# Taking the low parts of two turned tiles off VectorE: TensorE subtracts in PSUM, ScalarE copies out

## The chip, the cores and the metric

One core of one Trainium2 chip runs the whole layer. The metric is the device time of one execution in microseconds (us), smaller is better. Three executions of the kernel before took 1425.87, 1427.84 and 2563.96 us, with the median at 1427.84 us.

## What is computed

One layer of a decoder: norm, three kinds of attention, an output projection, and then a mixture of experts over 512 tokens of width 1024, with a final norm. Only the mixture of experts matters here:

```
logits = xf @ w_router + b_router              # 512 tokens, 32 experts, the best 4 of each token
gu   = xe @ w_gu[e] + b_gu[e]                  # 1024 x 2048 weights of each expert
gate = minimum(gu[..., 0::2], 7); up = clip(gu[..., 1::2], -7, 7)
act  = (up + 1) * (gate * sigmoid(1.702 * gate))
y    = act @ w_dn[e] + b_dn[e]                 # 1024 x 1024 weights
out[token] += gate_of_token * y
```

All is float32. TensorE multiplies in a rounded float32 format ("fp32r"), so the kernel splits each operand in a high part (rounded) and a low part (the rest), and adds two or three products: high times high, high times low, and low times high.

## The kernel before, in words

The rows of each expert stand in blocks: a wide block has 128 rows, a narrow one up to 64. There are 33 blocks here, numbered 0 to 32. From block 1 to 28 narrow and wide ones alternate in 14 pairs; the rest are wide. Each block needs twelve halves of weights of 1 MB: eight of gate-and-up (one slice of 128 of the inner dimension each), four of down (two slices each).

A half goes through three engines. SyncE's queue loads it into one of six raw buffers, and may reuse a buffer when VectorE has done with it (`lo_ready`). ScalarE copies it, rounded, to one of four slots of `w_hi` (`hi_m`, line 645). It may overwrite a slot when TensorE has used the half four before (`half_used`). VectorE subtracts, and writes the rest to `w_lo` (`lo_m`, line 1004). TensorE waits for it and multiplies.

Software pipelining is written out by hand, one function of each engine for each kind of step: `wide_after_wide`, `wide_after_narrow` and `narrow_after_wide`. Step b does the gate-and-up of block b and then the down of block b-1. In a step TensorE does gate-and-up slices 0 to 7, with the activations of the block before turned after slice 2 (`turn_acts`, eight transposes of 128 columns into the two PSUM banks 6 and 7), adds the bias, turns the gathered rows of the next block (`turn_rows`, into the same two banks) and does the four down halves. A wide block takes three products for each tile of 128x512. A narrow one takes two, as its high rows and its low rows stand side by side in one 128-column operand (64 columns each, in `hx` or `ha`). A third matmul group then adds the low rows' result to the high rows' (the fold): ScalarE copies the whole result out (`low_of_gate_up` line 820, `low_of_down` line 825), and TensorE adds its lower half shifted up (`fold_gate_up` line 1838, `fold_down` line 1846). Step b with b even is `wide_after_narrow` (gate-and-up wide, down narrow), b odd is `narrow_after_wide` (gate-and-up narrow, down wide).

The turned rows in banks 6 and 7 are split in the same manner: ScalarE copies the high part to `hx` or `ha` (`turn_x` line 799, `turn_act` line 804, and the narrow ones lines 809 and 814); VectorE then reads the bank again and subtracts, for the low part in `lx` or `la` (lines 1356 and 1361), or in the other 64 columns of `hx` or `ha` (lines 1367 and 1373). TensorE waits for the low rows (`xlo_ready`) ahead of gate-and-up slice 0, and for the low activations (`alo_ready`) ahead of `turn_rows`.

Each engine takes its instructions in the order written. Halves are called here by the number of `hi_m(GU + i)` and `lo_m(GU + i)` in a step: 4 to 7 are its gate-and-up slices 4 to 7, 8 to 11 its down halves, 12 to 15 the gate-and-up slices 0 to 3 of the next step. On VectorE, `clamp` (lines 1384 and 1386) needs the finished gate-and-up sums, and `activate` (line 1394) needs ScalarE's `sigmoid` (line 838). On ScalarE, `y_out_folded` (line 831) and `y_out` (line 845) write the finished rows, which GpSimd scatters to DRAM (line 610); GpSimd also gathers the next rows (line 587).

Of the kernel before, what the change touches and what calls it, by code (L numbers as in the profile page):

```python
# [104 lines left out]
def hymba_layer(nc, x, mem, attn_norm_g, mem_norm_g, w_in, diff_lambda_qk, diff_subln_g, w_mem_kv,  # L105
# [21 lines left out]
    with ExitStack() as ctx:  # L127
# [155 lines left out]
        ha, la = (R[:, i * D:(i + 1) * D].rearrange("p (k s) -> p k s", k=KT) for i in (2, 3))  # L283
        ones_r = R[:, 7 * D + P:7 * D + 2 * P]
# [36 lines left out]
        x_kept = sem("x_kept")  # L321
        ones_ready, bias_saved, bias_now_in = sem("ones_ready"), sem("bias_saved"), sem("bias_now_in")
# [312 lines left out]
        def _(a):  # L635
# [180 lines left out]

            def low_of_gate_up(n):
# [83 lines left out]
            def wide_after_narrow(b, narrow_next):  # L901
# [5 lines left out]
                for i in range(7, 12):  # L907
# [7 lines left out]
                for i in range(12, 16):  # L915
# [3 lines left out]
            def narrow_after_wide(b, folded):  # L919

                hi_m(GU + 4, b)
                if folded is not None:
                    y_out_folded(folded, column(b - 2), b * 16)
                hi_m(GU + 5, b)
# [3 lines left out]
                for i in range(7, 11):  # L928
# [7 lines left out]
                for i in range(13, 16):  # L936
# [39 lines left out]
        def _(v):  # L976
# [393 lines left out]
            def turn_act_narrow(q, n):  # L1370
                v.wait_ge(ahi_ready, n)
                high = ha[:, 4 * q:4 * q + 4, 0:NARROW_ROWS]
                v.tensor_tensor(ha[:, 4 * q:4 * q + 4, NARROW_ROWS:P], turned_rows[:, 4 * q:4 * q + 4, 0:NARROW_ROWS],
                                high.bitcast(F32), ALU.subtract).then_inc(alo_ready, 1)

# [65 lines left out]
            def wide_after_narrow(b, narrow_next):  # L1441
# [3 lines left out]
                turn_act_narrow(0, b * 2)  # L1445
                turn_act_narrow(1, b * 2 + 1)
# [4 lines left out]
                for q in range(2):  # L1451
                    if narrow_next:
                        turn_x_narrow(q, b * 2 + (3 + q))
                    else:
                        turn_x(q, b * 2 + (3 + q))
# [4 lines left out]
            def narrow_after_wide(b, folded):  # L1460
# [3 lines left out]
                turn_act(0, b * 2)  # L1464
                turn_act(1, b * 2 + 1)
                for i in range(7, 12):
                    lo_m(GU + i, b)
                turn_x(0, b * 2 + 3)
                turn_x(1, b * 2 + 4)
# [7 lines left out]
            with v.Fori(1, NARROW) as n:  # L1477
                wide_after_narrow(n * 2, True)
                narrow_after_wide(n * 2 + 1, n + 1)
            wide_after_narrow(LOOP_FROM - 2, False)  # L1480
# [52 lines left out]
        def _(pe):  # L1533
# [316 lines left out]
            def turn_rows(n_h):  # L1850

                pe.wait_ge(h_in, n_h)
                for k in range(KT):
                    ins = pe.transpose(psum[6 + k // 4][:, k % 4 * P:(k % 4 + 1) * P],  # L1854
                                       h_row[:, k * P:(k + 1) * P], ident)
                ins.then_inc(xtp_done, 1)

            def turn_acts(n):
                pe.wait_ge(act_ready, n)
                for k in range(KT):  # L1860
                    ins = pe.transpose(psum[6 + k // 4][:, k % 4 * P:(k % 4 + 1) * P],  # L1861
                                       act_by_slice[:, k, :], ident)
# [31 lines left out]
            def wide_after_wide(b, folded=None):  # L1894
# [3 lines left out]
                for k in range(GU):  # L1898
                    gate_up(k, GU + k, b)
                    if k == 0 and folded is not None:  # L1900
# [10 lines left out]
            def wide_after_narrow(b):  # L1911
# [3 lines left out]
                for k in range(GU):  # L1915
                    gate_up(k, GU + k, b)
                    if k == 2:
                        turn_acts(b)
                gu_bias(b)
# [3 lines left out]
                for j in range(DN):  # L1923
                    down(j, 2 * GU + j, b, narrow=True)

            def narrow_after_wide(b, n, between=None):

                pe.wait_ge(xlo_ready, b * 2 + 2)
                for k in range(GU):
                    gate_up(k, GU + k, b, between=between if k == 0 else None, narrow=True)  # L1930
                    if k == 0 and between is None:
                        fold_down(n - 1)
                    if k == 2:
                        turn_acts(b)
                gu_bias(b, narrow=True)
# [3 lines left out]
                for j in range(DN):  # L1939
                    down(j, 2 * GU + j, b)  # L1940
                    if j == 0:
                        fold_gate_up(n)

# [97 lines left out]
```

## Time and profile before

| | |
|---|---|
| median of 3 runs | 1427.84 us |
| the profiled execution, its own time | 1428.16 us |
| its span in the profile | 1426.5 us (1.7 us lie around it) |
| TensorE busy | 1331.1 us, 93% |
| VectorE busy | 1276.3 us, 89% |
| ScalarE busy | 1026.1 us, 72% |
| moved by DMA | 472.83 MB, mean 331 GB/s |
| granted TensorE clock, mean | 0.99 |

The profile is of one execution. Busy is the time in which an engine has an instruction running; a matmul's end is modelled, so back-to-back matmuls overlap in it, and a busy TensorE is not one at its peak. The pairs of blocks fill the span from about 320 to 1235 us. A pair is measured here from one `clamp` of a wide block to the next.

### The profile page before, as it was taken

How to read it: one execution, taken by the hardware profiler on the slowest of the kernel's cores; microseconds unless marked ns; L12 is line 12 of the kernel's file. 1: busy time of each engine (PE TensorE's matmuls, PEld its weight loads, DVE VectorE, ACT ScalarE, POOL GpSimd, SP SyncE). 2: the span in 40 equal slices, each digit the busy share in tenths (PEclk: the TensorE clock that was granted, in tenths of full speed). 3: DMA queues.
4: the chain of work that ended last, by engine and by line, in shares of the span. 5: the costliest groups of instructions: out<-in, count | busy, mean ns of one | idle time of the engine just before them, and what ended most of it. 6: DMA issues, size and time to landing. Idle time of an engine off the chain costs nothing.

```text
span 1426.5 us, 20070 instructions
## 1 busy us (share of the span) xinstructions
PE 1331.1 (93%) x6410; PEld 1058.9 (74%) x6410; DVE 1276.3 (89%) x1246; ACT 1026.1 (72%) x945; POOL 439.6 (31%) x286
## 2 busy tenths in 40 slices
PE   6999989898999999999999999999999999999996
PEld 5876866776877777787877777777878777788883
DVE  7448665689999999999999999999999999999998
ACT  5344444447788888878788888888787888877772
POOL 0000000023143536253444435362535444311100
PEclk9999999999999999999999999999999999999998
DMA  9511130279999999999999999999999999999994
GB/s 352 192 59 60 35 133 31 83 264 382 378 395 403 402 393 406 409 403 405 406 406 400 402 394 404 397 401 406 403 398 400 408 397 396 390 380 374 364 372 178
DMA packets 85573, 472.83 MB, mean 331 GB/s; under 512 B 16619, under 2 KB 16659, under 8 KB 34336
## 3 DMA queue, kind: packets, MB, share of 16 engines
q1 hardware_dynamic: 70736, 451.79, 79.6%
q0 software_dynamic: 14800, 20.55, 4.1%
q8 instruction: 23, 0.38, 0.1%
q14 instruction: 14, 0.11, 0.0%
HBM read 467.80 MB, written 22.02 MB: 343 GB/s over the span
## 4 chain that ended last, share of the span: by engine, by line
PE 50%; DVE 22%; issue 13%; DMA 7%; ACT 6%; POOL 0%; DVEq 0%; SPq 0%; POOLq 0%; ACTq 0%
DVE w_lo L1004 11%; PE gu_bank L1536 10%; PE gu_bank L1538 9%; PE gu_bank L1537 9%; DMA raw<-in_w_down_dram 5%; ACT w_hi L645 4%; PE turn_bank L1536 3%; PE turn_bank L1537 3%; PE turn_bank L1538 3%; DVE arena L1384 2%; PE bank L1536 1%; PE bank L1538 1%; PE bank L1537 1%; PE bank L1861 1%; DVE arena L1394 1%
## 5 line engine op out<-in xcount | busy, mean ns | idle before, releaser
L1004 DVE TENSOR_TENSOR w_lo<-raw,w_hi 128x2048 fp32r<-128x2048 f32 x409 | 916.4, 2283 | 61.1 <-ACT w_hi L645 60.1
L645 ACT ACTIVATE w_hi<-raw 128x2048 fp32r<-128x2048 f32 x409 | 771.9, 1921 | 120.7 <-PE gu_bank L1538 96.2
L610 POOL DMA_INDIRECT expert_rows<-arena x32 | 215.9, 6747 | 303.7 <-ACT arena L831 147.7
L1536 PE MATMUL gu_bank<-w_hi,turned 128*128 128x512 f32 x624 | 246.6, 395 | 3.8 <-DVE w_lo L1004 3.7
L1538 PE MATMUL gu_bank<-w_hi,turned 128*128 128x512 f32 x624 | 243.3, 390 | 0.0
L1537 PE MATMUL gu_bank<-w_lo,turned 128*128 128x512 f32 x624 | 243.1, 390 | 0.0
L1542 PE MATMUL gu_bank<-w_hi,turned 128*128 128x512 f32 x448 | 180.0, 402 | 29.2 <-DVE w_lo L1004 27.9
L1543 PE MATMUL gu_bank<-w_lo,turned 128*128 128x512 f32 x448 | 175.1, 391 | 0.0
L1536 PEld LDWEIGHTS gu_bank<-w_hi,turned 128*128 128x128 f32 x624 | 117.2, 188 | 33.6 <-DVE w_lo L1004 6.6
L584 POOL COPY arena<-arena 128x1 int32 (+1 forms) x32 | 53.0, 1657 | 285.7 <-PE bank L1854 275.1
L1538 PEld LDWEIGHTS gu_bank<-w_hi,turned 128*128 128x128 f32 x624 | 117.1, 188 | 24.8
L1537 PEld LDWEIGHTS gu_bank<-w_lo,turned 128*128 128x128 f32 x624 | 117.2, 188 | 23.2
L1542 PEld LDWEIGHTS gu_bank<-w_hi,turned 128*128 128x128 f32 x448 | 84.1, 188 | 60.2 <-DVE w_lo L1004 41.9
L1536 PE MATMUL turn_bank<-w_hi,turned 128*128 128x512 f32 (+1 forms) x320 | 125.6, 392 | 0.0
L1538 PE MATMUL turn_bank<-w_hi,turned 128*128 128x512 f32 (+1 forms) x320 | 123.5, 386 | 0.0
L1537 PE MATMUL turn_bank<-w_lo,turned 128*128 128x512 f32 (+1 forms) x320 | 123.5, 386 | 0.0
L1543 PEld LDWEIGHTS gu_bank<-w_lo,turned 128*128 128x128 f32 x448 | 84.2, 188 | 16.5
L838 ACT ACTIVATE arena<-gu_bank 128x1024 f32<-128x1024 f32 (+1 forms) x32 | 32.9, 1027 | 80.4 <-DVE arena L1386 80.4
L1542 PE MATMUL turn_bank<-w_hi,turned 128*128 128x512 f32 x224 | 88.6, 395 | 0.0
L1543 PE MATMUL turn_bank<-w_lo,turned 128*128 128x512 f32 x224 | 87.2, 389 | 0.0
L573 POOL DMA_DIRECT2D turned<-split_biases x132 | 70.0, 542 | 40.2 <-issue 38.7
L1536 PEld LDWEIGHTS turn_bank<-w_hi,turned 128*128 128x128 f32 x320 | 60.7, 190 | 11.8 <-issue 0.2
(343 smaller groups left out, 1786.4 us busy)
## 6 DMA issues: line engine op xcount, KB each, us to landing
raw<-in_w_gate_up_dram SPq DMA_DIRECT2D x264, 1024.0 KB, 9.5
raw<-in_w_down_dram SPq DMA_DIRECT2D x132, 1024.0 KB, 8.4
raw<-in_w_in_dram SPq DMA_DIRECT2D x10, 1024.0 KB, 7.2
raw<-in_w_out_dram SPq DMA_DIRECT2D x4, 1024.0 KB, 5.1
raw<-expert_rows SPq DMA_DIRECT2D x4, 1024.0 KB, 6.5
turned<-split_biases POOLq DMA_DIRECT2D x132, 4.0 KB, 6.7
raw<-in_w_mem_kv_dram SPq DMA_DIRECT2D x2, 1024.0 KB, 12.5
arena<-in_x_dram SPq DMA_DIRECT2D x1, 2048.0 KB, 13.9
```

The source lines that it names most:

```text
L573: pool.dma_start(bias_now[c * E:c * E + 2, :].unsqueeze(1), bias_rows[:, e, c // 2, c % 2, :]).then_inc(bias_now_in, 16)
L584: pool.tensor_copy(idx_gather, tok_i[:, column]).then_inc(idx_ready, 1)
L610: pool.indirect_dma_start(y_dram, bass.IndirectOffsetOnAxis(idx_scatter, 0), y_row, None, bounds_check=TOPK * S - 1, oob_is_err=False).the ...
L645: a.activation(home, raw_ap, ACT.Copy).then_inc(hi_ready, halves)
L838: a.activation(sig_t[0:rows, :], gu_psum[0:rows, :].rearrange("p (i two) -> p two i", two=2)[:, 0, :], ACT.Sigmoid, scale=ALPHA).then_inc( ...
L1004: v.tensor_tensor(home[1], raw_ap, home[0].bitcast(F32), ALU.subtract).then_inc(lo_ready, halves)
L1384: v.tensor_scalar(up_t[rows, :], pairs[:, 1, :], 1.0 + LIMIT, 1.0 - LIMIT, ALU.min, ALU.max).then_inc(up_ready, 1)
L1536: pe.matmul(bank, a[0], b[0], start=first, stop=False)
L1537: pe.matmul(bank, a[0], b[1], start=False, stop=False)
L1538: return pe.matmul(bank, a[1], b[0], start=False, stop=last)
L1542: pe.matmul(bank, a, b[0], start=first, stop=False)
L1543: return pe.matmul(bank, a, b[1], start=False, stop=last)
```

## The change

For the steps of the pairs (and not those of `wide_after_wide`, whose VectorE part is as it was) VectorE's eight subtractions of a pair are gone. In their place TensorE adds minus one times the high part to what stands in PSUM: a matrix with -1 on its diagonal (`minus_one`, made once by ScalarE) times the high part, one matmul per bank, of 512 columns for wide rows and 256 for narrow. Banks 6 and 7 then hold the low part, and ScalarE copies it out. The transposes are written as matmuls with `is_transpose` and a start flag on the first in each bank alone, so that the sum goes on.

The order is: `rest_of_acts` on TensorE after gate-and-up slice 4, `low_act` on ScalarE after its half 8; `rest_of_x` on TensorE after the third down half, `low_x` on ScalarE after its half 13. In `narrow_after_wide` `fold_down` moves from behind slice 0 to behind slice 1, and `y_out_folded` from behind half 4 to behind half 5 (in `wide_after_wide` too, where it matters in one step).

```diff
+            def low_x(n, rows=P):
+                low = lx[:, :, :] if rows == P else hx[:, :, NARROW_ROWS:P]
+                a.wait_ge(x_rest, n)
+                for q in range(2):
+                    ks = slice(4 * q, 4 * q + 4)
+                    a.activation(low[:, ks, :], turned_rows[:, ks, 0:rows], ACT.Copy).then_inc(xlo_ready, 1)
+            def low_act(n, rows=P):
...
+            a.activation(minus_one, ident, ACT.Copy, scale=-1.0)
...
             def narrow_after_wide(b, folded):        # ScalarE
                 hi_m(GU + 4, b)
+                hi_m(GU + 5, b)
                 if folded is not None:
                     y_out_folded(folded, column(b - 2), b * 16)
-                hi_m(GU + 5, b)
                 hi_m(GU + 6, b)
                 turn_act(0, b)
                 turn_act(1, b)
-                for i in range(7, 11):
+                hi_m(GU + 7, b)
+                hi_m(GU + 8, b)
+                low_act(b)
+                for i in range(9, 11):
                     hi_m(GU + i, b)
                 low_of_gate_up(b + 1)
...
-                for i in range(13, 16):
+                hi_m(GU + 13, b)
+                low_x(b)
+                for i in range(14, 16):
...
-            def wide_after_narrow(b, narrow_next):   # VectorE
+            def wide_after_narrow(b):
                 for i in range(4, 7):
                     lo_m(GU + i, b)
-                turn_act_narrow(0, b * 2)
-                turn_act_narrow(1, b * 2 + 1)
...
-                for q in range(2):
-                    if narrow_next:
-                        turn_x_narrow(q, b * 2 + (3 + q))
...
+            def rest_of_x(n, rows=P):                # TensorE
+                pe.wait_ge(xhi_ready, n * 2 + 4)
+                for q in range(2):
+                    ks = slice(4 * q, 4 * q + 4)
+                    ins = pe.matmul(turned_rows[:, ks, 0:rows], minus_one, hx[:, ks, 0:rows], start=False, stop=True,
+                                    skip_group_check=True)
+                ins.then_inc(x_rest, 1)
...
             def narrow_after_wide(b, n, between=None):
                 pe.wait_ge(xlo_ready, b * 2 + 2)
                 for k in range(GU):
                     gate_up(k, GU + k, b, between=between if k == 0 else None, narrow=True)
-                    if k == 0 and between is None:
+                    if k == 1 and between is None:
                         fold_down(n - 1)
                     if k == 2:
                         turn_acts(b)
+                    if k == 4:
+                        rest_of_acts(b)
...
                     down(j, 2 * GU + j, b)
                     if j == 0:
                         fold_gate_up(n)
+                    if j == 2:
+                        rest_of_x(b)
```

`wide_after_narrow` has the same additions with 64 rows (its last one turns 128 rows of the next block), and ScalarE's `low_act` and `low_x` at the same places.

## Rows read from the trace of the kernel before

**Rows 1.** Busy times of the whole span, from the page.
```profile
PE 1331.1 (93%) x6410; PEld 1058.9 (74%) x6410; DVE 1276.3 (89%) x1246; ACT 1026.1 (72%) x945; POOL 439.6 (31%) x286
```
**Rows 2.** Windows: an early pair, a late pair, one later wide block.
```profile
core 0: us, PE busy (x) PEld busy (x) DVE busy (x) ACT busy (x) POOL busy (x), PEclk, DMA share, GB/s
580.67:645.66 64.99, 61.60 (x287) 49.52 (x287) 63.80 (x39) 54.39 (x41) 29.25 (x16) 1.00 1.00 405
1037.64:1103.16 65.52, 61.82 (x287) 49.46 (x287) 63.89 (x39) 54.51 (x41) 29.85 (x16) 1.00 0.99 396
1306.50:1341.55 35.05, 35.05 (x165) 28.86 (x165) 32.95 (x20) 26.81 (x19) 5.22 (x9) 1.00 0.95 372
```
**Rows 3.** Timeline of VectorE in the early pair.
```profile
585.26 0.75 DVE L1367 TENSOR_TENSOR turned<-bank,turned 128x256 fp32r<-128x256 f32 x2
587.06 15.49 DVE L1004 TENSOR_TENSOR w_lo<-raw,w_hi 128x2048 fp32r<-128x2048 f32 x7
602.48 1.28 DVE L1361 TENSOR_TENSOR turned<-bank,turned 128x512 fp32r<-128x512 f32 x2
603.68 11.09 DVE L1004 TENSOR_TENSOR w_lo<-raw,w_hi 128x2048 fp32r<-128x2048 f32 x5
614.68 1.28 DVE L1356 TENSOR_TENSOR turned<-bank,turned 128x512 fp32r<-128x512 f32 x2
634.81 0.74 DVE L1373 TENSOR_TENSOR turned<-bank,turned 128x256 fp32r<-128x256 f32 x2
```
**Rows 4.** Timeline of ScalarE in the early pair.
```profile
583.18 1.03 ACT L838 ACTIVATE arena<-gu_bank 128x1024 f32<-128x1024 f32 x1 [2.03 <-DVE arena L1386]
584.11 0.65 ACT L809 ACTIVATE turned<-bank 128x256 fp32r<-128x256 f32 x2
584.63 7.33 ACT L645 ACTIVATE w_hi<-raw 128x2048 fp32r<-128x2048 f32 x4
591.84 1.03 ACT L825 ACTIVATE turned<-turn_bank 128x1024 fp32r<-128x1024 f32 x1
599.30 1.10 ACT L804 ACTIVATE turned<-bank 128x512 fp32r<-128x512 f32 x2
600.26 5.80 ACT L645 ACTIVATE w_hi<-raw 128x2048 fp32r<-128x2048 f32 x3
606.63 1.92 ACT L645 ACTIVATE w_hi<-raw 128x2048 fp32r<-128x2048 f32 x1 [0.57 <-DMA raw<-in_w_down_dram]
608.61 1.89 ACT L820 ACTIVATE turned<-gu_bank 128x2048 fp32r<-128x2048 f32 x1
612.19 1.08 ACT L799 ACTIVATE turned<-bank 128x512 fp32r<-128x512 f32 x2
618.37 1.02 ACT L838 ACTIVATE arena<-gu_bank 64x1024 f32<-64x1024 f32 x1 [3.29 <-DVE arena L1386]
```
**Rows 5.** Timeline of TensorE in the early pair.
```profile
589.40 0.50 PE L1542 MATMUL gu_bank<-w_hi,turned 128*128 128x512 f32 x1 [1.46 <-DVE w_lo L1004]
592.92 0.72 PE L1846 MATMUL turn_bank<-turned 128*128 128x512 f32 x2 [1.41 <-ACT turned L825]
606.01 0.50 PE L1542 MATMUL gu_bank<-w_hi,turned 128*128 128x512 f32 x1 [0.52 <-DVE w_lo L1004]
612.17 1.07 PE L1838 MATMUL gu_bank<-turned 128*128 128x512 f32 x4
613.08 0.39 PE L1536 MATMUL turn_bank<-w_hi,turned 128*128 128x512 f32 x1
621.24 0.39 PE L1536 MATMUL gu_bank<-w_hi,turned 128*128 128x512 f32 x1
```
**Rows 6.** Groups of instructions of one shape, whole span.
```profile
L1361 DVE TENSOR_TENSOR turned<-bank,turned 128x512 fp32r<-128x512 f32 x38 | 24.3, 682 | 0.0
L804 ACT ACTIVATE turned<-bank 128x512 fp32r<-128x512 f32 x38 | 20.9, 617 | 1.1 <-PE bank L1861 1.1
```
**Rows 7.** DMA queues in the stretch 600:604.
```profile
q1 hardware_dynamic: 229, 1.70, 100.9%
DMA packets 229, 1.70 MB, mean 426 GB/s; under 512 B 21, under 2 KB 21, under 8 KB 21
```
**Rows 8.** Waits of the whole span, who waited for whom.
```profile
ACT w_hi L645 <- DMA raw<-in_w_down_dram: 15.9, 23, 2.3
```

More of the change, by code:

```diff
@@ L283, in hymba_layer @@
         ha, la = (R[:, i * D:(i + 1) * D].rearrange("p (k s) -> p k s", k=KT) for i in (2, 3))
+        minus_one = R[:, 7 * D:7 * D + P]
         ones_r = R[:, 7 * D + P:7 * D + 2 * P]
@@ L815, in turn_act_narrow @@
                              ACT.Copy).then_inc(ahi_ready, 1)
+            def low_x(n, rows=P):
[5 more added lines that the diff above has]
+            def low_act(n, rows=P):
+                low = la[:, :, :] if rows == P else ha[:, :, NARROW_ROWS:P]
+                a.wait_ge(act_rest, n)
+                for q in range(2):
+                    ks = slice(4 * q, 4 * q + 4)
+                    a.activation(low[:, ks, :], turned_rows[:, ks, 0:rows], ACT.Copy).then_inc(alo_ready, 1)
             def low_of_gate_up(n):
@@ L906, in wide_after_narrow @@
                 turn_act_narrow(1, b)
-                for i in range(7, 12):
+                hi_m(GU + 7, b)
+                hi_m(GU + 8, b)
+                low_act(b, NARROW_ROWS)
+                for i in range(9, 12):
                     hi_m(GU + i, b)
@@ L914, in wide_after_narrow @@
                         turn_x(q, b + 2)
-                for i in range(12, 16):
+                hi_m(GU + 12, b)
+                hi_m(GU + 13, b)
+                low_x(b, NARROW_ROWS if narrow_next else P)
+                for i in range(14, 16):
                     hi_m(GU + i, b)
@@ L935, in narrow_after_wide @@
                 sigmoid(b + 1, NARROW_ROWS)
-                for i in range(13, 16):
+                hi_m(GU + 13, b)
+                low_x(b)
+                for i in range(14, 16):
                     hi_m(GU + i, b)
@@ L1853, in turn_rows, with rest_of_acts @@
                 for k in range(KT):
-                    ins = pe.transpose(psum[6 + k // 4][:, k % 4 * P:(k % 4 + 1) * P],
-                                       h_row[:, k * P:(k + 1) * P], ident)
+                    ins = pe.matmul(psum[6 + k // 4][:, k % 4 * P:(k % 4 + 1) * P], h_row[:, k * P:(k + 1) * P], ident,
+                                    start=k % 4 == 0, stop=True, is_transpose=True, skip_group_check=True)
                 ins.then_inc(xtp_done, 1)
+            def rest_of_x(n, rows=P):
+                pe.wait_ge(xhi_ready, n * 2 + 4)
+                for q in range(2):
+                    ks = slice(4 * q, 4 * q + 4)
+                    ins = pe.matmul(turned_rows[:, ks, 0:rows], minus_one, hx[:, ks, 0:rows], start=False, stop=True,
+                                    skip_group_check=True)
+                ins.then_inc(x_rest, 1)
+            def rest_of_acts(n, rows=P):
+                pe.wait_ge(ahi_ready, n * 2 + 1)
+                for q in range(2):
+                    ks = slice(4 * q, 4 * q + 4)
+                    ins = pe.matmul(turned_rows[:, ks, 0:rows], minus_one, ha[:, ks, 0:rows], start=False, stop=True,
+                                    skip_group_check=True)
+                ins.then_inc(act_rest, 1)
             def turn_acts(n):
@@ L1899, in wide_after_wide @@
                     gate_up(k, GU + k, b)
-                    if k == 0 and folded is not None:
+                    if k == 1 and folded is not None:
                         fold_down(folded)
@@ L1918, in wide_after_narrow @@
                         turn_acts(b)
+                    if k == 4:
+                        rest_of_acts(b, NARROW_ROWS)
                 gu_bias(b)
```

31 lines of the change are left out of this document (13 added, 18 removed).

## The prediction, made before the changed kernel was run

> **What bounds the kernel now.** I read the page first. Over the whole span TensorE is busy 93% and VectorE 89% [rows 1]. Shares of a span hide stages, so next come windows cut at the pairs [rows 2]. There are 13 whole pairs from clamp to clamp; the first five take 65.0 us each, the later ones 65.3 to 66.8, and one early and one late are shown. In the early one VectorE is busy 63.80 of 64.99 us, TensorE 61.60, ScalarE 54.39, and the DMA share is 1.00. So three resources are within 6% of the period, and the question is which has its wait last, and where. The timelines of one pair answer that, in two halves.
>
> From 606 us on TensorE runs without a gap (wide down, wide gate-and-up) until it comes to the next pair's narrow down; ScalarE and VectorE follow it half by half. I call this the wide stretch. The rest is the narrow stretch, from the clamp at 580.67 to 606.01. There TensorE needs only two products and is faster than its feeders: it waits at 589.40 and 606.01 for VectorE's low weights and at 592.92 for ScalarE's copy for the fold [rows 5]. VectorE works through it without a hole: seven low halves at 2.2 us from 587.06, two subtractions of activations at 602.48, and the half at 603.68 that TensorE waits for until 606.01 [rows 3]. ScalarE is also without a hole from 583.18 to the end of its three halves from 600.26 [rows 4], but the first of these is done at 602.2, 1.5 us ahead of VectorE's start at 603.7. So in the narrow stretch VectorE is the bound, ScalarE has a lead of 1.5 us, and in the wide stretch TensorE is the bound.
>
> **The change, part by part, in the early pair.**
>
> *VectorE.* Four merged groups go: 0.75, 1.28, 1.28 and 0.74 us [rows 3], 4.05 us of 63.80. Two of them stand where VectorE is the bound: the narrow x at 585.26 (next instruction 0.67 later) and the activations at 602.48 (1.20 later). By VectorE alone the half at 603.68 would be 1.9 us earlier. The other two lie in the wide stretch, where TensorE sets the pace; they are worth nothing by themselves, but the one at 614.68 makes the narrow clamp and so the sigmoid up to 1.2 us earlier.
>
> *ScalarE.* It gains four copies. A copy of a turned tile has not been seen on rows that hold a low part, but it is the same instruction as the one for the high part: for 128 rows two cost 1.10 us, with the next instruction 0.96 after the first's start, for 64 rows 0.65 and 0.52 [rows 4]. Per pair 2 x (0.96 + 0.52) = 3.0 us, more by some 0.05 for each wait. In the narrow stretch `low_x` (0.52) comes ahead of the half that TensorE waits for at 606.01, `low_act` (0.96) behind it. ScalarE's end of that half goes from 602.2 to 602.7; VectorE's low half then runs to about 604.9. The 1.9 us that VectorE gives shrink to 1.1, since ScalarE's lead is used up.
>
> The Trainium skill, "ScalarE: Activation LUTs", section "Rules for kernel authors", speaks against this part: additions, multiplications and the like belong on VectorE and not on ScalarE. This case's rows say otherwise for this shape: a copy out of PSUM takes 617 ns on ScalarE, the subtraction 682 ns on VectorE [rows 6]. Were a copy twice as dear as the rows have it, another 0.5 us would stand ahead of the half that TensorE waits for, and the sum below would end at some 1440 us; by the rows it is 1432, and the sum goes by them.
>
> *TensorE.* It gains eight matmuls per pair: four of 512 columns, four of 256. None with this operand is in the trace; the nearest is the fold of gate-and-up, four of 512 columns in 0.91 us from 612.17 to 613.08 [rows 5], 0.23 each. From below: 0.12 for 256 columns if it goes with the columns. From above: the fold after a wait at 592.92, two matmuls in 0.57 us. I take 0.46 for the wide pair and 0.3 for the narrow, in the wide stretch without a stall, 0.55 in the narrow stretch with one.
>
> *The narrow stretch.* TensorE before: fold at 592.92, then its work to 605.33, then the wait for the low half until 606.01 (that is the 0.52, which the view counts from the modelled end). After: slice 1 is done before the fold, and the fold waits for ScalarE's copy, which is 0.5 later for `low_x`: it starts at 593.5. What follows is slices 2 to 6 with the transposes: 605.33 - 593.49 = 11.84 before, less slice 1 (1.85), so 10.0. To that comes `rest_of_acts` (0.55), and a wait of about 0.6 for ScalarE's high copy of the activations, which ends at about 601.0, when TensorE is there at 600.4. Sum: 593.5 + 0.55 for the fold + 10.0 + 0.6 + 0.55 = 605.2, against 604.9 for the low half. So slice 7 starts at 605.25 in place of 606.01: a gain of 0.75 us, not of 1.9. If the wait for the high copy isn't there, the low half limits and the gain is 1.1. If both feeders were free of ScalarE, it is 1.9.
>
> *The wide stretch.* `rest_of_x` puts 0.46 ahead of wide gate-and-up, so TensorE comes to slice 0 at 621.24 - 0.75 + 0.46 = 620.95. But there it waits for the low x, now from ScalarE. ScalarE's chain after: half 8 done at 604.5, `low_act` to 605.5, halves 9 and 10 to 609.1, `low_of_gate_up` (1.78, to the next start [rows 4]) 610.9, half 11 612.7; VectorE's low half 11 ends at 614.9, the clamp 2.4 later, sigmoid to 618.3, half 13 to 620.15, `low_x` to 621.25. TensorE waits 0.35 us. `rest_of_acts` with 64 rows adds 0.3 in slice 4. Its waits and those of the narrow `rest_of_x` are for copies that ended before, in the timelines, so they cost nothing.
>
> *The moved `y_out_folded`* lets half 5 go ahead and makes the scatter 2.4 us later. The scatter has more than 10 us until its row buffer is wanted. I put it at nothing. `minus_one` is one small copy ahead of block 1; nothing waits there that shows.
>
> Sum per pair: -0.75 + 0.46 + 0.35 + 0.3 = +0.36 us. Times 14 pairs: +5.0 us. From below: -1.9 + 0.35 + 0.12 x 2 = -1.3 per pair, -18 us. From above: no gain in the narrow stretch, 0.57 for each of the four TensorE groups and 0.35: +2.6, +37 us. I take the value of the walk, since each row that it uses stands in the same pair. The sum is made against 1428.16, the profiled execution's own time, 0.3 above the median of the runs; from the median it gives 1432.8, and I say 1432.
>
> The DMA share is a second reason for a small effect. A pair needs 65 us at a share of 1.00. In the wide block the share is 0.95 of 35.05 us, 33.3 us for one block, or 66.6 for two; the DMA work of two blocks is as long as the pair [rows 2]. If that is so, no pair gets shorter than some 64.5 us, whatever the engines do. ScalarE waited 23 times for a down half, 15.9 us in all, 2.3 at most [rows 8]: where the narrow stretch ends the buffers do run out.
>
> **The rivals.**
>
> *A: VectorE's relief counts* (the walk's lower side). -1.9 in the narrow stretch, +0.8 for TensorE in the wide one, no wait for the low x: -1.1 per pair, 1412 us. For it: VectorE is the busiest engine of the pair. Against it: ScalarE without a hole, and the DMA share. Where weights alone move, 1.70 MB go at 426 GB/s at a share of 100.9% [rows 7]; a pair moves 26.3 MB at 405, so at 426 throughout it would take 61.8 us, and A would have room. The Trainium skill, "DMA: Bandwidth & Descriptors", section "Where 436 GB/s comes from", puts the ceiling of the fabric at 435 GB/s; an estimate from that page is 60.5 us for the pair's bytes. The trace's stretch at 426 lies just under it.
>
> *B: DMA holds the pair.* Gains and costs both vanish in the wait for weights: 65.0 to 65.4 per pair as now, 1428 us. For it: share 1.00. Against it: ScalarE's waits for DMA are only 15.9 us.
>
> *C: slower.* The DMA's lateness and ScalarE's new load add up at one place: half 10, behind `low_act`. If it lands 2.3 us after ScalarE is ready (the longest of rows 8, at every pair), then `low_of_gate_up`, the fold behind it on TensorE, half 11, the clamp, the sigmoid and `low_x` are all late in a row, and TensorE stands at slice 0 for the low x. ScalarE reaches half 10 at 607.3, so half 10 starts at 609.6, `low_x` ends at 623.6, 2.35 later than in the walk: +2.7 per pair, 1466 us. It decides from the first tenth of lateness on, since `low_x` is already what TensorE waits for, and passes 2% from 1.6 us on. Against it: in the kernel before the landing was at 606.6, 0.7 ahead of where ScalarE now comes.
>
> **How the numbers follow.** Forecast 0.48 (1432, own range 1425 to 1440); A 0.17; B 0.20; C 0.15, more than half of it with a lateness under 1.6 us. Two percent, about what a measurement of this kernel can tell from no change, is 28.6 us, or 2.0 us per pair. Faster by that needs a pair under 63 us, past even A: 0.02. Slower by that is C's far part: 0.06. Within: 0.92. The range takes A's upper part and C's lower: 1414 to 1446.
>
> **What would show it.** Right: VectorE's busy time about 59.8 us of a pair, ScalarE's 57.5; ScalarE without a hole from the sigmoid to half 11; TensorE waiting at slice 0 of wide gate-and-up for ScalarE's copy, and no more at slice 7 of narrow for VectorE; pairs at 65.2 to 65.7 us. Wrong: pairs at 64 or less, with ScalarE's copies ending well ahead of TensorE; or waits of ScalarE for DMA grown past 2 us per pair.

## The result, and the profile after

The changed kernel takes 1430.88 us (median of 11 runs) where the kernel before takes 1426.3 us (median of 11 runs). The ratio is 1.0025, with a 95% interval of 1.0014 to 1.0037: 2 to 5 us slower, far inside the 2%. Ratios and intervals leave out the executions in a slow state that both kernels fall into now and then (1687.69, 1895.49 and 2563.96 us here). The forecast was 1432.

The profiled execution of the changed kernel took 1435.34 us, which is 4.5 above its median. It had lost 4.2 us before the first pair began (389.87 us against 385.68), where TensorE waited 2.7 us for a small bias transfer and 2.6 for rows that GpSimd gathers (1.5 and 1.8 in the kernel before); what makes the rest was not followed. Experiment 3, the changed kernel with one line moved, has its first pair at 383.60, so the change isn't the reason. The pairs are therefore compared by their own length. First the busy times, from the page of the kernel after; they answer to [rows 1]. The lines below them are the chain of work that ended last, by line, of the kernel after and then of the kernel before.

```profile
PE 1360.8 (95%) x6522; PEld 1076.9 (75%) x6522; DVE 1232.9 (86%) x1134; ACT 1065.3 (74%) x1058; POOL 221.2 (15%) x286
...
ACT w_hi L647 12%; PE gu_bank L1549 10%; PE gu_bank L1551 9%; PE gu_bank L1550 9%; DMA raw<-in_w_gate_up_dram 6%; DVE w_lo L1034 4%; PE turn_bank L1549 2%; PE turn_bank L1551 2%; PE turn_bank L1550 2%; PE bank L1549 2%; PE bank L1551 1%; PE bank L1550 1%; DVE arena L1410 1%; DVE arena L1408 1%; DMA raw<-in_w_down_dram 1%
```

```profile
DVE w_lo L1004 11%; PE gu_bank L1536 10%; PE gu_bank L1538 9%; PE gu_bank L1537 9%; DMA raw<-in_w_down_dram 5%; ACT w_hi L645 4%; PE turn_bank L1536 3%; PE turn_bank L1537 3%; PE turn_bank L1538 3%; DVE arena L1384 2%; PE bank L1536 1%; PE bank L1538 1%; PE bank L1537 1%; PE bank L1861 1%; DVE arena L1394 1%
```

VectorE lost 43.4 us of busy time, ScalarE gained 39.2, TensorE 29.7. In the chain ScalarE's copy of the high part now leads with 12% (4% before), and VectorE's subtraction has 4% (11% before). GpSimd's busy time fell from 439.6 to 221.2 us, though nothing that it does was changed; more of that at the end.

Windows of an early and a late pair of the kernel after, cut from clamp to clamp as in [rows 2]:

```profile
core 0: us, PE busy (x) PEld busy (x) DVE busy (x) ACT busy (x) POOL busy (x), PEclk, DMA share, GB/s
...
586.09:651.50 65.41, 63.55 (x295) 50.61 (x295) 60.80 (x31) 57.05 (x49) 12.29 (x16) 1.00 0.99 400
...
1045.12:1110.91 65.79, 63.77 (x295) 50.51 (x295) 60.82 (x32) 57.17 (x49) 12.69 (x16) 1.00 1.00 396
```

VectorE is at 60.80 us and ScalarE at 57.05 (59.8 and 57.5 were named beforehand: VectorE gave 3.0 us per pair and not 4.0, ScalarE took 2.7 and not 3.1), and the early pair takes 65.41 us where 65.35 was worked out. Over the 13 whole pairs the mean is 65.55 us (852.18 / 13), before it was 65.26 (848.39 / 13): +0.29 us. Times 14 that is 4.1 us. The one step behind the pairs that has the reordering, a wide block after a wide one, took 0.78 us less (34.15 against 34.93), which leaves 3.3 us; the ratio of the runs says 2.0 to 5.3. The 0.78 isn't a fixed gain: in experiments 10 and 11, with the same reordering, that step took 35.83 and 35.89 us, at a granted clock of 0.95.

Now the same pair on ScalarE and TensorE. It starts at 586.09 where [rows 4, 5] start at 580.67, so 5.42 is to be taken off to lay them on each other. ScalarE after:

```profile
588.60 1.03 ACT L856 ACTIVATE arena<-gu_bank 128x1024 f32<-128x1024 f32 x1 [2.04 <-DVE arena L1410]
...
593.66 0.67 ACT L825 ACTIVATE turned<-bank 128x256 fp32r<-128x256 f32 x2
...
609.80 1.16 ACT L833 ACTIVATE turned<-bank 128x512 fp32r<-128x512 f32 x2
...
614.36 1.98 ACT L838 ACTIVATE turned<-gu_bank 128x2048 fp32r<-128x2048 f32 x1
616.11 2.02 ACT L647 ACTIVATE w_hi<-raw 128x2048 fp32r<-128x2048 f32 x1
...
625.60 1.06 ACT L825 ACTIVATE turned<-bank 128x512 fp32r<-128x512 f32 x2
```

ScalarE has no hole from the sigmoid at 588.60 to the end of half 11 at 618.13, as was said beforehand. TensorE after; the number in brackets is its idle time before the instruction, and what ended it:

```profile
594.45 0.49 PE L1555 MATMUL gu_bank<-w_hi,turned 128*128 128x512 f32 x1 [0.84 <-ACT turned L825]
598.89 0.72 PE L1859 MATMUL turn_bank<-turned 128*128 128x512 f32 x2 [0.23 <-ACT turned L843]
...
606.43 0.74 PE L1885 MATMUL bank<-turned 128*128 128x512 f32 x2 [0.40 <-ACT turned L806]
...
610.69 0.39 PE L1555 MATMUL gu_bank<-w_hi,turned 128*128 128x512 f32 x1
...
612.62 0.50 PE L1843 MATMUL gu_bank<-turned 2*128 2x512 f32 x4
...
616.74 1.07 PE L1851 MATMUL gu_bank<-turned 128*128 128x512 f32 x4
623.08 0.61 PE L1876 MATMUL bank<-turned 128*128 128x512 f32 x2
626.80 0.49 PE L1549 MATMUL gu_bank<-w_hi,turned 128*128 128x512 f32 x1 [0.38 <-ACT turned L825]
```

Every listed wait of TensorE's matmuls in this pair is now for ScalarE, none for VectorE. The fold was worked out for 593.5 + 5.42 = 598.9 and stands at 598.89; `rest_of_acts` for 606.4 (ScalarE's high copy at about 601.0 after the shift) and stands at 606.43; the low x for 626.7, and it ends at 625.60 + 1.06 = 626.66. Slice 7 of narrow gate-and-up, worked out for 605.25 + 5.42 = 610.67, starts at 610.69: the narrow stretch gains 0.74 us by its start. ScalarE's own stamps in between lie up to 0.2 us earlier than worked out (`low_of_gate_up` ends by 616.11, the start of half 11, against 616.3). TensorE's wide slice 0 waits 0.38 us for the low x (0.35 was said). One thing shows that was not named: at 594.45 TensorE waits 0.84 us for the narrow low x too. It costs nothing, as the fold at 598.89 would have waited for ScalarE anyway. Up to wide slice 0 the pair has then lost 0.14 us (40.71 us from its clamp, 586.09 to 626.80, against 40.57 before, 580.67 to 621.24); the other 0.27 of the 0.41 are lost in the wide gate-and-up behind it.

Of the waits for weights, in the stretch of the pairs (385 to 1235 us), the kernel before has this row:

```profile
ACT w_hi L645 <- DMA raw<-in_w_down_dram: 11.6, 20, 0.9
```

After the change, two such waits and 0.5 us were listed in the same stretch:

```profile
ACT w_hi L647 <- DMA raw<-in_w_down_dram: 0.5, 2, 0.2
```

The list misses waits that are shorter than the overlap of two neighbouring copies, so it is better to look when half 10 starts on ScalarE, counted from the pair's clamp. In the five pairs of 65.40 to 65.42 us that is 26.46 to 26.48 us; in the other eight it is 26.63 to 26.92, and they take 65.50 to 65.79. This is the copy in the pair from 651.50, at 26.92:

```profile
678.42 1.92 ACT L647 ACTIVATE w_hi<-raw 128x2048 fp32r<-128x2048 f32 x1 [0.25 <-DMA raw<-in_w_down_dram]
```

### The profile page after: what moved, and what is told of

It is laid out like the page before. It is cut to its first block, busy times and chain, and to the rows that moved or that the text cites. A ratio compares the mean times of both kernels' runs of the same rounds, so it can differ in the third digit from the quotient of the medians.

```text
span 1433.7 us, 20243 instructions
## 1 busy us (share of the span) xinstructions
PE 1360.8 (95%) x6522; PEld 1076.9 (75%) x6522; DVE 1232.9 (86%) x1134; ACT 1065.3 (74%) x1058; POOL 221.2 (15%) x286
## 4 chain that ended last, share of the span: by engine, by line
PE 48%; ACT 18%; DVE 11%; issue 11%; DMA 10%; POOL 0%; ACTq 0%; SPq 0%; DVEq 0%; POOLq 0%
ACT w_hi L647 12%; PE gu_bank L1549 10%; PE gu_bank L1551 9%; PE gu_bank L1550 9%; DMA raw<-in_w_gate_up_dram 6%; DVE w_lo L1034 4%; PE turn_bank L1549 2%; PE turn_bank L1551 2%; PE turn_bank L1550 2%; PE bank L1549 2%; PE bank L1551 1%; PE bank L1550 1%; DVE arena L1410 1%; DVE arena L1408 1%; DMA raw<-in_w_down_dram 1%
## 5 line engine op out<-in xcount | busy, mean ns | idle before, releaser
L612 POOL DMA_INDIRECT expert_rows<-arena x32 | 53.5, 1673 | 404.7 <-ACT arena L863 213.3
L586 POOL COPY arena<-arena 128x1 int32 (+1 forms) x32 | 17.7, 554 | 407.0 <-PE bank L1867 396.7
```

The costliest lines, as they stand in the source:

```text
L586: pool.tensor_copy(idx_gather, tok_i[:, column]).then_inc(idx_ready, 1)
L612: pool.indirect_dma_start(y_dram, bass.IndirectOffsetOnAxis(idx_scatter, 0), y_row, None, bounds_check=TOPK * S - 1, oob_is_err=False).the ...
```

## The experiments

The theory, called the walk below, is that of the prediction: the hand-offs between the engines set the pair, and each can be followed from row to row. The main rival is that DMA holds the pair. After the first four runs the theory was changed to one with two bounds, the walk's pace and DMA's, and the next four test that; the last three test the order, the fastest version and a smaller change. Lengths of pairs are from clamp to clamp in the profile of each kernel.

**1. The reorderings alone.** In the kernel before:

```diff
             def narrow_after_wide(b, folded):        # ScalarE, and wide_after_wide
                 hi_m(GU + 4, b)
+                hi_m(GU + 5, b)
                 if folded is not None:
                     y_out_folded(folded, column(b - 2), b * 16)
-                hi_m(GU + 5, b)
...
-                    if k == 0 and between is None:   # TensorE, and wide_after_wide
+                    if k == 1 and between is None:
                         fold_down(n - 1)
```

> The kernel before with only the two reorderings: fold_down behind slice 1, y_out_folded behind half 5. Walk (the hand-offs between the engines set the pair): the wait at the fold goes, but slice 7 waits for VectorE's low half as before, so pairs stay at 65.0 to 65.4 us; the one wide step that has the reordering takes 34.15 in place of 34.93 us; ratio 0.999 to 1.000. Rival (the reorderings carry part of the result): pairs move by 0.3 us or more, ratio away from 1 by 0.003.

Measured: 1427.82 us, ratio 1.0007 (0.9995 to 1.0018). The first two pairs took 64.99 and 64.98 us, the mean is 65.24, and the wide step 34.28. So the order alone moves the pairs of the kernel before by less than 0.05 us, as expected.

**2. Narrow low parts back on VectorE**, the wide ones as in the changed kernel:

```diff
-                hi_m(GU + 7, b)                      # ScalarE, wide_after_narrow
-                hi_m(GU + 8, b)
-                low_act(b, NARROW_ROWS)
-                for i in range(9, 12):
+                for i in range(7, 12):
                     hi_m(GU + i, b)
...
-                low_x(b, NARROW_ROWS if narrow_next else P)
...
+                turn_act_narrow(0, b * 2)            # VectorE, and turn_x_narrow behind lo_m(GU + 11, b)
+                turn_act_narrow(1, b * 2 + 1)
...
-                        rest_of_acts(b, NARROW_ROWS) # TensorE
...
-                        rest_of_x(b, rows_next)
```

> The changed kernel with the narrow low parts (x and activations) back on VectorE; the wide ones stay on TensorE and ScalarE. Walk: ScalarE has no copy ahead of the half that slice 7 needs and is 0.5 us earlier all the way to the low x, TensorE has 0.3 us less in the wide stretch: pairs 64.5 to 64.7 us, ratio to the kernel before about 0.996. Rival (DMA holds the pair at 65.0): pairs 65.0 or more, ratio 1.000 or above, and ScalarE's waits for DMA grow by what is saved. Rival (VectorE's load is what counts, and this takes only 2.5 of the 4.05 us away): slower than the changed kernel.

Measured: 1428.12 us, ratio 1.0003 (0.9991 to 1.0014). Neither the walk nor its main rival had it whole. These are the second and the third pair:

```profile
446.80:511.47 64.67, 62.90 (x291) 50.20 (x291) 61.77 (x35) 56.02 (x45) 27.24 (x16) 1.00 1.00 408
511.47:576.96 65.49, 63.08 (x291) 50.12 (x291) 61.96 (x35) 56.22 (x45) 15.98 (x16) 1.00 0.99 399
```

The first two pairs take 64.63 and 64.67 us, just what the walk says, and from the third on they lie between 64.6 and 65.9, with a mean over all 13 of 65.23. ScalarE's waits for weights begin in the third pair, 0.52 us at half 10. The gain is there for as long as a stock of loaded weights lasts, and is then taken back; a pair that waited long can be followed by a short one (65.90 and then 64.61).

**3. The wide low x ahead of half 13**, in the changed kernel:

```diff
                 sigmoid(b + 1, NARROW_ROWS)
-                hi_m(GU + 13, b)
                 low_x(b)
+                hi_m(GU + 13, b)
```

> The changed kernel with ScalarE's copy of the wide low x ahead of half 13 and not behind it. Walk: TensorE's wait of 0.35 us at slice 0 goes, half 13 is still in time for slice 1, pairs 65.0 to 65.1 us in place of 65.4, ratio to the kernel before 0.999 to 1.000. Rival (that wait is a shadow of a DMA limit): pairs stay at 65.4 us, and the time shows up in another wait.

Measured: 1433.45 us, ratio 1.004 (1.0025 to 1.0054), no gain over the changed kernel, so the 0.999 to 1.000 that the walk gave is missed. Again the first two pairs are the walk's (64.94 and 64.96 us), and later ones 65.5 to 65.9, mean 65.53. In these the waits for a down half are back, 6.2 us in 11 cases, where the changed kernel had 0.5. All are at half 10: it starts 26.47 us behind the clamp in the first pair, and 27.07 to 27.50 in the last 11.

**4. Less to load, kernel before.** Each down half loads 0.5 MB:

```diff
-                sp.dma_start(raw[:, i % 6, :].rearrange("p (k n) -> p k n", k=2),
-                             dn_dram[bass.ds(e, 1), :, 2 * j:2 * j + 2, :]
+                sp.dma_start(raw[:, i % 6, 0:D].rearrange("p (k n) -> p k n", k=1),
+                             dn_dram[bass.ds(e, 1), :, 2 * j:2 * j + 1, :]
```

> The kernel before, where each down half loads only the first of its two slices (the second is what the buffer held), 4 MB less per pair of 26. Engines do all their work. Walk: only ScalarE's wait for DMA goes (0.57 us once per pair, 1.2 in late ones), and it isn't on the path in the early pairs: 64.9 to 65.0 us for all pairs, late ones too, ratio 0.995 to 0.999. Rival (DMA holds the pair): the pair falls by more than 1 us, towards what the engines need, about 63.5, ratio 0.985 or less.

Measured: 1421.45 us, ratio 0.9962 (0.9949 to 0.9974). All 13 pairs take 64.96 to 65.02 us, late ones too. The second slice of each half is left out, so the result is not the layer's. With 15% fewer bytes the kernel doesn't come under 65.0, so DMA isn't what holds its early pairs; and the later pairs' 65.3 to 65.5 are DMA's.

**5. to 8. The same loads in four kernels**: the changed one (run 5), that of experiment 2 (run 6), the changed one with each subtracting matmul cut to 32 columns (run 7), and that of experiment 2 with the low x ahead of half 13 (run 8).

```diff
-                    ins = pe.matmul(turned_rows[:, ks, 0:rows], minus_one, hx[:, ks, 0:rows], start=False, stop=True,
+                    ins = pe.matmul(turned_rows[:, ks, 0:8], minus_one, hx[:, ks, 0:8], start=False, stop=True,
                                     skip_group_check=True)
```

> The changed kernel, where each down half loads only the first of its two slices. Two bounds (the engines' hand-offs give 65.4 us per pair here and DMA what lies above it, as in the later pairs at 65.6): all 13 pairs at 65.4 us, ratio to the kernel before 0.999 to 1.000. Rival (DMA holds the changed kernel in all pairs): below 65.2 us. Rival (what lengthens later pairs is not DMA): they stay at 65.6 us.

> Narrow low parts back on VectorE, and each down half loads only the first of its two slices. Two bounds: the gain of the first two pairs of that kernel (64.6 us) now holds in all 13, so 0.35 us less per pair than the kernel before had with the same loads (65.0), ratio to the kernel before 0.991 to 0.993. Rival (later pairs were long for another reason than DMA): a mean of 65.2 us or more stays, ratio 0.996 or above.

> The changed kernel with each of TensorE's subtracting matmuls cut to 32 columns, so that the low parts are mostly not subtracted, and down halves loaded by one slice. All waits stay, TensorE's columns go. Walk: the narrow stretch loses 0.35 of the 0.55 us and slice 4 of the wide one 0.15, while the 0.3 us ahead of slice 0 is covered by the wait for the low x: pair 0.2 to 0.4 us below the changed kernel's with the same loads (65.4), so 65.0 to 65.2. Rival (TensorE's matmuls are the whole cost): 64.6 or less. Rival (the waits on ScalarE are the whole cost): 65.3 to 65.4.

> As the kernel with narrow low parts on VectorE and half the down loads, and ScalarE's wide low x ahead of half 13. Walk: TensorE's wait at slice 0 goes, and slice 1 needs half 13's low part, which is then 1.0 us later than without: pairs 64.2 to 64.5 us. Rival (half 13 later costs as much as the low x earlier gives): 64.6 us or more.

| | pairs, us | ratio to the kernel before, full loads |
|---|---|---|
| 5: changed kernel | 65.39 to 65.45 | 0.9979 (0.9965 to 0.9992) |
| 6: narrow parts on VectorE | 64.58 to 64.64 | 0.9905 (0.9877 to 0.9934) |
| 7: matmuls of 32 columns | 65.39 to 65.41 | 0.9978 (0.9965 to 0.9991) |
| 8: as 6, low x early | 64.31 to 64.37 | 0.9881 (0.9853 to 0.9909) |

Run 5: the changed kernel's own pace is 65.4 us. Run 6: the first pairs' 64.6 of experiment 2 hold to the end. Run 8 gives 64.33, inside what was expected. In none of the four does ScalarE wait for weights. Run 7 is a miss: the walk wanted 0.2 to 0.4 us for TensorE's columns, and the pair moves by 0.01 us (means of 65.41 and 65.40). The number is that of the rival "the waits on ScalarE are the whole cost", but what follows shows that this isn't so either. TensorE in run 5, then in run 7:

```profile
597.51 0.73 PE L1885 MATMUL bank<-turned 128*128 128x512 f32 x2 [0.42 <-ACT turned L806]
603.66 0.50 PE L1843 MATMUL gu_bank<-turned 2*128 2x512 f32 x4
...
614.12 0.62 PE L1876 MATMUL bank<-turned 128*128 128x512 f32 x2
617.87 0.49 PE L1549 MATMUL gu_bank<-w_hi,turned 128*128 128x512 f32 x1 [0.41 <-ACT turned L825]
```

```profile
597.87 0.40 PE L1885 MATMUL bank<-turned 128*128 128x32 f32 x2 [0.37 <-ACT turned L806]
...
602.00 0.50 PE L1555 MATMUL gu_bank<-w_hi,turned 128*128 128x512 f32 x1
...
604.04 0.51 PE L1843 MATMUL gu_bank<-turned 2*128 2x512 f32 x4
...
614.50 0.29 PE L1876 MATMUL bank<-turned 128*128 128x32 f32 x2
618.24 0.49 PE L1549 MATMUL gu_bank<-w_hi,turned 128*128 128x512 f32 x1 [0.60 <-ACT turned L825]
```

Run 7's pair lies 0.37 us later than run 5's in these stamps. In the narrow stretch the shorter matmuls bring TensorE to slice 7 earlier, but there its weight load waits 0.42 us for VectorE's low half, and slice 7 starts at 602.00, only 0.1 us ahead of run 5's: this was the next bound, as the prediction had it (604.9 against 605.2). At the bias (604.04 and 603.66) nothing of it is left. What the shorter matmuls free ahead of slice 0 comes back as a longer wait for ScalarE, 0.60 in place of 0.41 us. And in the wide gate-and-up two matmuls of 32 columns take as long as two of 256: from slice 0 to the bias it is 23.15 us in both (617.87 to 641.02, and 618.24 to 641.39), against 22.88 in the kernel before (621.24 to 644.12). The 0.27 us is the cost of two more matmuls there, and 32 columns cost as much as 256. Run 6, whose transposes are written in the same new way but which lacks these two matmuls, has 22.90 us for the same way (614.09 to 636.99), so it isn't the transposes.

**9. The reorderings undone in the changed kernel**:

```diff
                 hi_m(GU + 4, b)
-                hi_m(GU + 5, b)
                 if folded is not None:
                     y_out_folded(folded, column(b - 2), b * 16)
+                hi_m(GU + 5, b)
...
-                    if k == 1 and between is None:
+                    if k == 0 and between is None:
                         fold_down(n - 1)
```

> The changed kernel with the two reorderings undone: fold_down behind slice 0 and y_out_folded behind half 4 again. Walk: TensorE stands at the fold with slice 1 still to do, 1.85 us more behind it; 0.4 of that is covered by the wait for the high activations and 0.4 by the wait for the low x, so pairs of 66.3 to 66.6 us, ratio to the kernel before 1.011 to 1.014. Rival (the order matters as little here as in the kernel before): 65.4 to 65.7 us, ratio 1.003.

Measured: 1447.17 us, ratio 1.0135 (1.0117 to 1.0153): the size expected, but not for the reason. The pairs alternate between 65.8 (seven of them) and 67.4 us (six), and their mean is 66.54. TensorE at the fold of the pair from 585.6, and the clock around it:

```profile
598.37 0.74 PE L1859 MATMUL turn_bank<-turned 128*128 128x512 f32 x2 [2.33 <-ACT turned L843]
```

```profile
core 0: us, PE busy (x) PEld busy (x) DVE busy (x) ACT busy (x) POOL busy (x), PEclk, DMA share, GB/s
...
534.00:537.00 3.00, 3.00 (x16) 2.47 (x15) 2.81 (x2) 3.00 (x4) 0.61 (x1) 1.00 0.95 317
...
597.00:600.00 3.00, 1.63 (x7) 1.35 (x8) 3.00 (x2) 3.00 (x4) 0.00 (x0) 0.98 1.00 380
600.00:603.00 3.00, 3.00 (x9) 2.32 (x8) 2.60 (x2) 2.46 (x4) 0.84 (x1) 0.50 0.99 358
```

The column behind GpSimd's busy time is the granted clock. TensorE stands 2.33 us for ScalarE's copy, in short and long pairs alike. In every second pair the clock is then at 0.50, its level of 1.2 GHz, for the 3 us from 600 to 603, and nine matmuls start in them where 16 do in the like stretch of the pair before (534 to 537, clock 1.00). That is the 1.6 us between 65.8 and 67.4. The order by itself costs 0.4 us per pair (65.8 against 65.4), not the 1.0 that the walk had; the clock costs 0.75 on average. The step behind the pairs has 35.92 us in place of 34.15, at a clock of 1.00. That the sum falls into the expected range is luck.

**10. The kernel of run 8 with all loads.**

> Narrow low parts on VectorE, wide low x ahead of half 13, all loads: the kernel that ran at 64.33 us per pair with half the down loads. Two bounds: one to three pairs at 64.3 us, then DMA's pace, a mean of 65.2 to 65.4 us, ratio to the kernel before 0.998 to 1.001. Rival (DMA takes only a part back): a mean of 64.8 or less, ratio 0.994, faster than both kernels.

Measured: 1429.59 us, ratio 1.0019 (1.0008 to 1.0031). Its first pair and its fourth:

```profile
384.66:449.02 64.36, 62.80 (x291) 50.20 (x291) 61.60 (x36) 55.97 (x45) 24.98 (x16) 1.00 1.00 401
578.46:644.99 66.53, 63.09 (x291) 50.13 (x291) 61.87 (x36) 56.18 (x45) 11.82 (x16) 1.00 0.99 395
```

The mean of its 13 pairs is 65.29 us. Short pairs come back later too (64.34 to 64.63 us, the fifth, ninth, eleventh and last), each behind a long one. The clock was at 1.00 in all of these, and half 10 started 28.41 us behind the clamp in the fourth pair, against 25.94 in the first. What the engines win is given back in waits of ScalarE for weights, 18.8 us for down halves and 4.3 for gate-and-up (385 to 1235 us), twice those of the kernel before:

```profile
ACT w_hi L647 <- DMA raw<-in_w_down_dram: 18.8, 22, 1.5
ACT w_hi L647 <- DMA raw<-in_w_gate_up_dram: 4.3, 15, 0.4
```

**11. The wide activations alone** on TensorE and ScalarE, everything else as in experiment 1:

```diff
                 hi_m(GU + 7, b)                      # ScalarE, narrow_after_wide
                 hi_m(GU + 8, b)
+                low_act(1 if folded is None else folded + 1)
...
-                turn_act(0, b * 2)                   # VectorE, narrow_after_wide
-                turn_act(1, b * 2 + 1)
...
                     if k == 2:                       # TensorE, narrow_after_wide
                         turn_acts(b)
+                    if k == 4:
+                        rest_of_acts(b)
```

> The kernel before with the two reorderings and only the wide activations' low part on TensorE and ScalarE; all x and the narrow activations stay on VectorE. Walk: slice 7 of narrow gate-and-up starts 1.1 us earlier, but slice 1 of the wide one then waits for low half 13, which VectorE's chain through x, clamp and activate brings no sooner: first pairs 64.8 to 65.0 us, later ones as DMA allows, ratio 0.999 to 1.001. Rival (VectorE's 1.2 us in the narrow stretch count in full): first pairs 64.0 us.

Measured: 1426.49 us, ratio 0.9991 (0.9981 to 1.0001); first pairs 64.70 and 64.75 us, a little better than expected, mean 65.25. TensorE waits for VectorE at slice 1 of the wide gate-and-up, as expected:

```profile
490.19 0.50 PE L1547 MATMUL gu_bank<-w_hi,turned 128*128 128x512 f32 x1 [0.33 <-DVE w_lo L1017]
```

No version beats both kernels by more than the measurement's noise. With all loads, five kernels whose first pairs take from 64.4 to 65.0 us (the kernel before and experiments 1, 2, 10 and 11) all have a mean of 65.23 to 65.29. Experiment 3, at 64.94 in its first pair, is the exception, with 65.53.

## Why the prediction was right, and where it was not

*What bounds the kernel.* Right for the early pairs: VectorE in the narrow stretch, TensorE in the wide one, ScalarE 1.5 us ahead. It was right also that VectorE's relief would stop at ScalarE: in the changed kernel TensorE's matmuls wait for ScalarE alone, with VectorE's low half as the next bound, 0.1 us behind, in the narrow stretch (run 7). One reading was off: the later pairs of the kernel before don't reach 66.8 us. That window ended 1.25 us behind the clamp at 1234.07; they take 65.13 to 65.56.

*ScalarE.* The four copies cost about what the rows of the high copies said: 57.05 us busy against 54.39, 2.7 us where 3.0 was said, and the walk's stamps are met within 0.1 us on TensorE and 0.2 on ScalarE. That VectorE gives 1.9 us and the narrow stretch gains only 0.75 was right: the fold, `rest_of_acts` and the low x were where the walk had them (slice 7 came 0.74 us earlier). A copy was not twice as dear on ScalarE as the rows of before have it: two narrow low copies out of PSUM (128x256 each) took 0.67 us together, as the two high ones do. A copy twice as dear would have meant some 1440 us by the prediction's estimate; the trace and the 1430.88 us speak for the rows. The Trainium skill, "ScalarE: Activation LUTs", section "Rules for kernel authors", has additions and multiplications on VectorE rather than ScalarE; for a plain fp32 copy out of PSUM this trace doesn't bear that out, with 617 ns against 682 for VectorE's subtraction [rows 6].

*TensorE.* The size was near (0.27 us measured for the narrow matmuls in the wide stretch, 0.3 said), the reason wasn't: the bound from below went with the columns, and run 7 shows that for these short ones the number of matmuls counts there, not their columns (32 cost what 256 do). The 0.46 us of `rest_of_x` were counted as a term of the sum. Run 7 shows that they are none: ahead of slice 0 ScalarE's low x ends last, and TensorE's own work there is free up to 0.4 us. The sum came out well because the wait for the low x had been added as what was left above TensorE's time. So of the pair's own 0.41 us, 0.27 are TensorE's two more matmuls in the wide gate-and-up, and 0.14 are what ScalarE's low x comes later than slice 0 stood before.

*The moved fold.* The prediction cost it at nothing beside the walk. In the kernel before that holds for the pairs (experiment 1). In the changed kernel the move carries weight: undone, the kernel is at 1.0135. The cost without it was not worked out in the prediction, and the clock's part of it, 0.75 us per pair on average, was in no theory.

*DMA.* The prediction held B, that DMA holds the pair, at 0.20, and named 64.5 us as what no pair would get under. Here a step failed: DMA's pace is no floor for each pair but for the mean. Single pairs ran at 64.3 to 64.7 us with all loads, as long as the stock in the six buffers allowed, and the mean then came out at 65.23 to 65.29 for the three kernels whose first pairs were shortest (experiments 2, 10 and 11). The place where the pair loses it is half 10: in experiment 2 it starts 25.95 to 26.05 us behind the clamp in the three pairs of 64.6 to 64.7 us, and 27.31 behind it in that of 65.90; with fewer bytes it starts at the same point in every pair (26.45 to 26.47 us in run 5). It follows for the price of rival A (1412 us): even had the engines given it, DMA would in all likelihood have taken it back, as it did in experiments 2 and 10. The changed kernel's own pace, 65.41, lies above that of DMA, so it pays its cost in full, while the kernel before ran its later pairs at DMA's pace already. So the changed kernel's +0.29 us per pair has three parts. The walk's is 0.41 (65.41 against 65.00). From this go 0.26 that the kernel before lost to the lateness of half 10 (65.26 in place of 65.00). And 0.14 come on top, which the changed kernel loses in the same way (65.55 against 65.41). The prediction multiplied the early pair's +0.36 by 14 as if all pairs were like it; that the forecast lies 1.1 us from the result is in part luck, as these two losses, and the 0.78 us of the step behind the pairs, were not in it.

*Rival C* came, but in small. Its mechanism, half 10 late behind `low_act` and then everything behind it, is what lengthens eight of the 13 pairs, by the 0.14 us on average: in the pair from 651.50 half 10 starts 0.45 us late and the pair is 0.38 longer. It was right that it starts to count from the first tenths on. Only the size was far off: the 2.3 us of [rows 8] stand ahead of these pairs, whose longest wait is 0.9 us, and since ScalarE comes to half 10 later now (26.46 us behind the clamp, where it began at 25.96 in the pair of [rows 4] after waiting 0.57), most of the lateness is covered.

*What stays open.* Experiment 3 has an engine pace of about 64.95 us and still a mean of 65.53, above the 65.25 of the others. It loses this at half 10, which starts 0.6 to 1.0 us late; but why the half lands so late there, and some tenths late in the changed kernel, though both run slower than the kernels at 65.25, isn't shown. Nor is it why the clock falls in every second pair of experiment 9 and not in each.

## What to carry to other kernels

Taking work off the busiest engine gains only the lead that the next one has: here ScalarE was 1.5 us ahead of VectorE, and 0.5 us of its new copies stood in front of the half that all waited for, so 1.9 us became 0.75. Walk one period in absolute times, engine by engine, before and after; here that was within 0.2 us at each stamp. Do the same for a late period: its first stamp that has moved names what holds it, also where a list of waits shows nothing. And where several resources lie within 1% of each other, take the load off one in an experiment (fewer bytes, fewer columns) to see each one's own pace: the first periods of a loop may show a gain that a full buffer pays for.

## What the runs showed of the hardware

In these traces a GpSimd instruction that issues a scatter was long where VectorE ran subtractions with both inputs in SBUF without a hole, and it ended about where that run ended. In experiment 2, GpSimd and then VectorE:

```profile
464.65 13.79 POOL L612 DMA_INDIRECT expert_rows<-arena  x1 [13.12 <-ACT arena L849]
```

```profile
453.19 24.30 DVE L1028 TENSOR_TENSOR w_lo<-raw,w_hi 128x2048 fp32r<-128x2048 f32 x11
478.38 2.29 DVE L1028 TENSOR_TENSOR w_lo<-raw,w_hi 128x2048 fp32r<-128x2048 f32 x1 [0.88 <-ACT w_hi L647]
```

The scatter's issue starts at 464.65 and ends at 478.44; VectorE's eleven subtractions end at 477.49 and a hole of 0.88 us follows. In the changed kernel, whose VectorE has small holes, the same instruction takes 1.76 us; in the kernel before it took 6.78 and ended within the subtraction that has one input in PSUM [rows 3].

```profile
604.49 1.76 POOL L612 DMA_INDIRECT expert_rows<-arena  x1 [13.68 <-ACT arena L849]
```

The hole here is small: one subtraction ends at 605.32 and the next starts at 605.45. Of the 218.4 us that GpSimd's busy time lost, 162.4 are these issues (215.9 to 53.5 us for 32 of them), and 57.5 are two kinds of small copies, which got shorter too. It wasn't on the path in any of these kernels, and no run here took it alone. The Trainium skill, "SBUF — State Buffer", section "Who interferes with whom", has VectorE instructions with two SBUF inputs contend with those of GpSimd that read SBUF; the trace agrees, with 13.79 against 1.76 us for one such issue.

The second is the clock in experiment 9: behind a stall of 2.33 us, the same in each pair, it was at 1.2 GHz for 3 us in every second pair only. A stall can thus cost twice, once in waiting and once in the clock, and its cost is no fixed number per period.
